# Attention of a hybrid encoder layer rebuilt: values with keys on partitions, meta tokens as a key row, one bias table

## The chip, the cores and the metric

One core of a Trainium2 chip runs the whole layer. The metric is the device time of one execution in microseconds, the median of the runs shown. TensorE multiplies matrices, VectorE (DVE in the profile) and ScalarE (ACT) work element by element, GpSimd (POOL) works element by element and issues transfers, SyncE (SP) issues transfers.

## The reference, cut to what matters

```python
h = concat(meta_tokens, x)                       # 16 meta tokens; x: 1024 and 512 tokens, 1024 features
q, k, v, B, C, xc, ga, gc = split(h @ w_in)
# 8 heads of 64; tokens lie on a grid 64 wide; each query sees a window of 8 rows x 16 columns and the 16 meta keys
p = softmax(concat(q @ k_meta, where(in_window, q @ k_window + rpb[dy, dx], -inf)))
att = (p_meta @ v_meta + p_window @ v_window) @ w_att_proj
conv = (B * conv3(C * xc)) @ w_conv_proj
h = LN1(ALPHA * h + (sigmoid(ga) * att + sigmoid(gc) * conv) @ w_out)
y = LN2(ALPHA * h + experts(h))                  # top 1 of 4 groups, then top 2 of 8 experts
```

Outputs of the meta tokens are dropped. All is float32.

## The kernel before

Every large product is made of three products of two-part operands: an operand is rounded by ScalarE (the "hi" part) and VectorE subtracts to get the rest (the "lo" part); TensorE then does hi x hi, hi x lo and lo x hi (L949 to L953). The attention's own products are plain float32, which TensorE issues as two records each; transposes are one record.

**project_qkv** (L86) goes through twelve blocks of 128 columns of w_qkv (four for queries, four for keys, four for values). A block is eight steps of four column parts (512, 352, 344, 344 tokens), three products each; ScalarE and VectorE copy the sums out and GpSimd stores the block, features on partitions, to DRAM.

**mixer** (L347) takes three tiles of 512 tokens: tiles 0 and 1 are the long sequence, tile 2 the short one. In each tile a first loop runs over four head pairs p. A pair has 48 "chunks": chunk (grp, k) is step k of 8 of the projection of one of six weight blocks (C, xc and B for two blocks of 128 channels), three products of 512 columns. Between the chunks a pair's four attention units are done, unit cb being 16 columns of the grid for both heads, 128 queries and 384 keys (12 grid rows x 32 columns). The generator attention_schedule (L318) gives one order that all engines follow, each in its own queue:

```python
    for cb in range(NCB):
        for step, gap in (("scores", 5), ("turn0", 3), ("turn1", 3)):
            yield step, cb
            for chunk in range(chunk, chunk + gap):
                yield "chunk", divmod(chunk, KD)
            chunk += 1
```

In "scores" TensorE does the values step of head 1 of the unit before, turns the unit's values from features on partitions to keys on partitions (L1000), and makes for each head the product of queries and keys, a product of an identity with a mask added to it (L1013), and the product with the meta keys (L1015). VectorE adds the bias, taken from a plane of the table, and finds the maximum (L795, L803, L811); ScalarE takes the exponential and its sum (L658). In "turn0" the probabilities of head 0 are turned (L983) and VectorE copies them to SBUF (L818); in "turn1" those of head 1, which ScalarE copies (L668). The values step (L965) has the probabilities as the stationary operand, so that outputs come with queries on partitions; ScalarE scales them by the reciprocal of the sum (L629), TensorE turns them back (L988), ScalarE and VectorE make the two parts (L634, L777).

In the same queues stand the chunks' own tasks. At k = 0 of a group ScalarE rounds the next weights (L605) and VectorE splits them (L753). At k = 1 of groups 2 and 5 VectorE does the convolution (L837 to L849). At k = 7 of groups 0 and 3 ScalarE copies bank 0 (L685), at k = 7 of groups 2 and 5 VectorE multiplies by the gate (L854).

Transfers: SyncE issues the weights, the keys (two transfers a pair) and the bias planes (eight a pair); GpSimd the queries and values, and copies queries (L561) and values (L564) into the order of the units. After the first loop come the merge, the output product, the first layer norm by subtiles of 128 tokens (moments L894, L588 and L590 on GpSimd for the reciprocal root, L908, the gain on GpSimd L593, L913) and the router.

**route** (L1141) sorts tokens to experts and **experts** (L1364) does them. Gathers of tokens are issued by GpSimd (L1456); after the first two it issues four small transfers that only count up semaphores (L1479).

## Time and profile before

| | us |
|---|---|
| median of 3 runs | 2470.23 (2468.72 to 2473.95) |
| the profiled execution, its own time | 2469.43 |
| its span, first to last instruction | 2467.9 |
| TensorE matmul busy | 2256.8 (91%) |
| VectorE busy | 1327.3 (54%) |
| ScalarE busy | 1020.7 (41%) |
| GpSimd busy | 308.4 (12%) |

The profile is of one execution. Times are microseconds from its first instruction; a line number such as L803 is one of the kernel; "out<-in" names the tiles written and read. "[1.82 <-DVE w_lo]" behind an entry is the idle time ahead of it on its engine and what ended it. "x4" merges entries. The clock is TensorE's granted clock as a share of 2.4 GHz.

### The profile page before, as it was taken

The numbers are of one execution on the slowest core, as the hardware profiler recorded it, in microseconds if no ns is written. First come the engines' busy times: TensorE is split into PE (matmuls) and PEld (weight loads), VectorE is DVE, ScalarE is ACT, GpSimd is POOL, SyncE is SP. The second block draws the span as 40 slices with busy tenths as digits, with TensorE's granted clock in tenths as the row PEclk, the third lists the DMA queues.
The fourth block names the chain that finished last, engine by engine and source line by source line (L and its number), as shares of the span: only waits on it lengthen the run. The fifth ranks groups of instructions, "written<-read, shape, count | busy, mean of one in ns | idle before, by whom it ended". The sixth has DMA issues, their size and how long they took to land. (4 is left out here: it accounts for less than half of the span.)

```text
span 2467.9 us, 37688 instructions
## 1 busy us (share of the span) xinstructions
PE 2256.8 (91%) x10782; PEld 1821.1 (74%) x10783; DVE 1327.3 (54%) x1979; ACT 1020.7 (41%) x1292; POOL 308.4 (12%) x357
## 2 busy tenths in 40 slices
PE   7996999999999999999999999956999999999910
PEld 6996777788777778877777788755888887887810
DVE  5330444433544443344444433466896768898648
ACT  3111344444323443441334344205775656777411
POOL 0001000000110000002000000111222212223223
PEclk9998999999979999998999999967999999999965
DMA  6323323233512232234223122228998879999845
GB/s 240 141 94 98 108 81 115 65 99 96 163 65 81 81 115 87 89 131 129 81 81 111 55 98 93 97 98 285 385 392 315 336 262 392 393 392 392 309 196 204
DMA packets 170156, 434.62 MB, mean 176 GB/s; under 512 B 13648, under 2 KB 13968, under 8 KB 169104
## 3 DMA queue, kind: packets, MB, share of 16 engines
q1 hardware_dynamic: 149488, 357.37, 41.9%
q0 software_dynamic: 16608, 63.12, 7.0%
q10 hardware_dynamic: 4032, 13.80, 1.4%
q8 instruction: 12, 0.20, 0.0%
q14 instruction: 16, 0.13, 0.0%
HBM read 393.25 MB, written 40.99 MB: 176 GB/s over the span
## 5 line engine op out<-in xcount | busy, mean ns | idle before, releaser
L1543 DVE TENSOR_TENSOR e_lo<-e_raw,e_hi 128x2048 fp32r<-128x2048 f32 x192 | 431.5, 2285 | 95.6 <-ACT e_hi L1493 89.0
L1493 ACT ACTIVATE e_hi<-e_raw 128x2048 fp32r<-128x2048 f32 x192 | 359.5, 1910 | 100.7 <-issue 70.4
L951 PE MATMUL bank<-x_hi,w_hi 128*128 128x512 f32 x960 | 394.8, 411 | 0.0
L753 DVE TENSOR_TENSOR w_lo<-w_raw,w_hi 128x1024 fp32r<-128x1024 f32 (+1 forms) x169 | 194.3, 1150 | 362.1 <-ACT w_hi L605 362.1
L952 PE MATMUL bank<-x_lo,w_hi 128*128 128x512 f32 x960 | 377.2, 393 | 0.0
L953 PE MATMUL bank<-x_hi,w_lo 128*128 128x512 f32 x960 | 376.8, 392 | 0.0
L1609 PE MATMUL e_ps<-e_hi,e_x_hi 128*128 128x512 f32 x576 | 232.9, 404 | 6.2 <-DVE e_x_lo L1550 5.8
L1610 PE MATMUL e_ps<-e_lo,e_x_hi 128*128 128x512 f32 x576 | 229.0, 398 | 0.0
L1611 PE MATMUL e_ps<-e_hi,e_x_lo 128*128 128x512 f32 x576 | 228.8, 397 | 0.0
L951 PEld LDWEIGHTS bank<-x_hi,w_hi 128*128 128x128 f32 x960 | 181.6, 189 | 41.4
L953 PEld LDWEIGHTS bank<-x_hi,w_lo 128*128 128x128 f32 x960 | 181.5, 189 | 40.5
L952 PEld LDWEIGHTS bank<-x_lo,w_hi 128*128 128x128 f32 x960 | 182.1, 190 | 31.4
L605 ACT ACTIVATE w_hi<-w_raw 128x1024 fp32r<-128x1024 f32 (+1 forms) x169 | 168.2, 995 | 61.5 <-PE bank L953 45.7
L1609 PEld LDWEIGHTS e_ps<-e_hi,e_x_hi 128*128 128x128 f32 x576 | 109.1, 189 | 35.6 <-issue 10.0
L1611 PEld LDWEIGHTS e_ps<-e_hi,e_x_lo 128*128 128x128 f32 x576 | 109.0, 189 | 26.7
L1610 PEld LDWEIGHTS e_ps<-e_lo,e_x_hi 128*128 128x128 f32 x576 | 109.3, 190 | 25.0
L1472 POOL DMA_INDIRECT y_rows<-e_y,e_out_index x36 | 66.2, 1838 | 474.3 <-DVE e_y L1586 474.3
L1609 PE MATMUL e_ps<-e_hi,e_h_hi 128*128 128x512 f32 x288 | 117.7, 409 | 6.8 <-DVE e_h_lo L1581 6.8
L1611 PE MATMUL e_ps<-e_hi,e_h_lo 128*128 128x512 f32 x288 | 114.7, 398 | 0.0
L1610 PE MATMUL e_ps<-e_lo,e_h_hi 128*128 128x512 f32 x288 | 114.6, 398 | 0.0
L658 ACT ACTIVATE prob<-sbias,small 128x400 f32<-128x400 f32 x96 | 60.5, 631 | 115.7 <-DVE small L811 100.8
L307 PE MATMUL qkv_ps<-rest_lo,qkv_w_hi 128*128 128x344 f32 (+1 forms) x288 | 93.3, 324 | 0.0
(269 smaller groups left out, 3876.4 us busy)
## 6 DMA issues: line engine op xcount, KB each, us to landing
e_raw<-in_w_e_gate SPq DMA_DIRECT2D x64, 1024.0 KB, 8.8
e_raw<-in_w_e_up SPq DMA_DIRECT2D x64, 1024.0 KB, 10.4
e_raw<-in_w_e_down SPq DMA_DIRECT2D x64, 1024.0 KB, 11.3
w_raw<-in_w_cxb SPq DMA_DIRECT2D x72, 512.0 KB, 3.4
w_raw<-in_w_gates SPq DMA_DIRECT2D x72, 512.0 KB, 3.3
c_y<-y_rows SPq DMA_DIRECT2D x24, 512.0 KB, 10.8
qkv<-qkv_res POOLq DMA_DIRECT2D x12, 776.0 KB, 3.5
bias<-in_bias_planes SPq DMA_DIRECT2D x96, 96.0 KB, 3.7
```

The costliest lines, as they stand in the source:

```text
L307: pe.matmul(ps, w_hi[:, s, w], low, start=False, stop=False)
L605: act.activation(w_hi[:, half % 2, 0:width], w_raw[:, half % 2, 0:width], ACT.Copy)\
L753: dve.tensor_tensor(w_lo[:, half % 2, 0:width], w_raw[:, half % 2, 0:width], w_hi[:, half % 2, 0:width].bitcast(F32), ALU.subtract).then_i ...
L951: pe.matmul(ps, w_hi[:, half % 2, w], hi, start=start, stop=False)
L952: pe.matmul(ps, w_hi[:, half % 2, w], lo, start=False, stop=False)
L953: return pe.matmul(ps, w_lo[:, half % 2, w], hi, start=False, stop=stop)
L1472: pool.indirect_dma_start(out=y_rows, in_=y[:, s, :], in_offset=None, out_offset=bass.IndirectOffsetOnAxis(ap=out_index[:, s:s + 1], axis=0))\
L1493: act.activation(hi[:, slot, :], raw[:, slot, :], ACT.Copy).then_inc(hi_ok[part], 1)
L1543: dve.tensor_tensor(lo[:, slot, :], raw[:, slot, :], hi[:, slot, :].bitcast(F32), ALU.subtract)\
L1609: pe.matmul(out[:, :], left_hi[:, t], hi[:, slot, w], start=(first and j == 0), stop=False)
L1610: pe.matmul(out[:, :], left_hi[:, t], lo[:, slot, w], start=False, stop=False)
L1611: last = pe.matmul(out[:, :], left_lo[:, t], hi[:, slot, w], start=False, stop=(last_k and j == 3))
```

## The change

The values are projected apart, with tokens on partitions: after the eight blocks of queries and keys, the whole w_v (512 columns) is loaded and split in four parts, and for 13 tiles of 128 tokens TensorE makes eight steps of three products of 512 columns; ScalarE copies the sums out, GpSimd stores rows to v_rows. In the mixer, values are loaded with keys on partitions for each unit, by transfers of up to four grid rows, and are turned no more. The 16 meta tokens are written into one further grid row of the keys, so that one product per head gives all scores; a table score_bias of (tile, pair, unit), made on the host, holds bias, mask and zeros for the meta keys. A tile has 11, 12 or 8 grid rows and the meta row: 384, 416 or 288 scores a head, in 3, 4 or 3 chunks of 128.

The schedule has three steps a unit, "scores", "turn" and "values", after 4, 5 and 3 chunks, for both heads at once. VectorE normalises the probabilities of both heads in the step "scores". The heads' probabilities are turned into two banks; VectorE copies head 0, ScalarE head 1. In the values step the values are the stationary operand, so that outputs come with features on partitions, head 0 in partitions 0 to 63 and head 1 in 64 to 127, and need no turning back.

GpSimd issues queries, keys, biases and values; SyncE only the weights and the tokens. The loop over tiles is written out on all engines. In the first layer norm the gain is part of VectorE's first instruction and the scaling by the reciprocal root part of its second; GpSimd still computes the root, and no longer applies the gain. The four small transfers of experts move into route, behind its iotas. The tasks at the chunks (rounding, split, convolution, copies) are not changed.

```diff
+def score_bias(rpb):
+    b = np.full((NT, HP, NCB, P, 2, KEY_MAX * KCOLS), NEG, np.float32)
+    by_pair = rpb.reshape(HP, 2, 2 * WIN_H - 1, 2 * WIN_W - 1)
     for t in range(NT):
+        rows = 16 if t < 2 else 8
         for r in range(ROWS_T):
+            row = ROW_FIRST[t] + r
+            rs = min(max(row - WIN_H // 2, 0), rows - WIN_H)
+            a, dy = rs - KEY_BASE[t], rs - row + WIN_H - 1
             for i in range(16):
                 for cb in range(NCB):
+                    col = cb * 16 + i
+                    ws = min(max(col - WIN_W // 2, 0), GRID - WIN_W)
+                    c, dx = ws - key_start(cb), ws - col + WIN_W - 1
+                    here = b[t, :, cb, r * 16 + i].reshape(HP, 2, KEY_MAX, KCOLS)
+                    here[:, :, a:a + WIN_H, c:c + WIN_W] = by_pair[:, :, dy:dy + WIN_H, dx:dx + WIN_W]
+                    here[:, :, KEY_ROWS[t], meta_at(cb):meta_at(cb) + NMETA] = 0.0
+    return b.reshape(NT * HP * NCB, P, 2, KEY_MAX * KCOLS)
...
+            for c in range(4):
+                if c < 2:
+                    sp.wait_ge(w_lo_ok, nblk + c + 1)
+                else:
+                    sp.wait_ge(v_lo_ok, c - 1)
+                sp.dma_start(w_raw[:, c % 2, :], a["w_v"][:, c * D:(c + 1) * D]).then_inc(v_raw_in[c % 2], 16)
+                if c < 2:
+                    load_edge(sp, FB - 2 + c, c, FB - 1 + c)
...
+            def v_high(c):
+                act.wait_ge(v_raw_in[c % 2], c // 2 * 16 + 16)
+                act.activation(v_hi[:, c * D:(c + 1) * D], w_raw[:, c % 2, :], ACT.Copy).then_inc(w_hi_ok, 1)
             high(2 * i + 1, i, 1)
             copy_out(2 * i, i, 0, 1.0)
+            v_high(0)
+            v_high(1)
             copy_out(2 * i + 1, i, 1, 1.0)
+            v_high(2)
+            v_high(3)
...
+            pe.wait_ge(v_lo_ok, 4)
+            for j in range(nv):
+                if j < 8:
+                    pe.wait_ge(ev_act, nblk + 1 + j // 4)
+                    pe.wait_ge(ev_dve, nblk + 1 + j // 4)
+                else:
+                    pe.wait_ge(v_out_ok, j - 7)
+                at = j * P if j < nv - 1 else NCOL - P
+                for k in range(KD):
+                    if at < TILE:
+                        high, low = x_hi[:, k, at:at + P], x_lo[:, k, at:at + P]
+                    else:
+                        high, low = (x[:, k, at - TILE:at - TILE + P] for x in (rest_hi, rest_lo))
+                    ps, w = bank[j // 4 % 2][j % 4][:, :], slice(k * DATT, (k + 1) * DATT)
+                    pe.matmul(ps, high, v_hi[:, w], start=(k == 0), stop=False)
+                    pe.matmul(ps, high, v_lo[:, w], start=False, stop=False)
+                    last = pe.matmul(ps, low, v_hi[:, w], start=False, stop=(k == KD - 1))
+                last.then_inc(w_used, 1)
...
-        for step, gap in (("scores", 5), ("turn0", 3), ("turn1", 3)):
-            yield step, cb
+        for gap, step in ((4, "scores"), (5, "turn"), (3, "values")):
             for chunk in range(chunk, chunk + gap):
                 yield "chunk", divmod(chunk, KD)
             chunk += 1
-    for step in ("drain_values", "drain_turn"):
-        yield step, NCB - 1
-        for chunk in range(chunk, chunk + 2):
-            yield "chunk", divmod(chunk, KD)
-        chunk += 1
+            yield step, cb
...
-        score, turned, outp = bank[3:5], bank[5], bank[6]
+        score, turned, outp = bank[3:5], (bank[5], bank[7]), bank[6]
...
+            def load_keys(t, p):
+                g = t * HP + p
+                pool.wait_ge(scores_ok, g * 2 * NCB + 1)
+                rows_t = KEY_ROWS[t] * GRID
+                pool.dma_start(key[:, 0:rows_t], qk[bass.ds(p + HP, 1), :, bass.ds(KEY_FIRST[t] * GRID, rows_t)]
+                               .rearrange("a p n -> p (a n)")).then_inc(key_in, 16)
+                for at in META_COLS:
+                    pool.dma_start(key[:, rows_t + at:rows_t + at + NMETA], qk[bass.ds(p + HP, 1), :, NTOK:NCOL]
+                                   .rearrange("a p n -> p (a n)")).then_inc(key_in, 16)
...
+            def load_bias(t, p, cb):
+                g = t * HP + p
+                if not isinstance(g, int) or g > 0:
+                    pool.wait_ge(max_ok, g * 2 * NCB - 2 * NCB + cb * 2 + 4)
+                pool.dma_start(bias[:, cb, :, 0:n_keys(t)],
+                               a["score_bias"][bass.ds(g * NCB + cb, 1), :, :, 0:n_keys(t)]
+                               .rearrange("a p h n -> p (a h) n")).then_inc(bias_in[cb], 16)
+            def load_values(t, p, cb):
+                g = t * HP + p
+                if not isinstance(g, int) or g > 0:
+                    pool.wait_ge(pv_ok, g * NCB - NCB + cb + 2)
+                for j in range(-(-KEY_ROWS[t] // 4)):
+                    n = min(4, KEY_ROWS[t] - 4 * j)
+                    first = (KEY_FIRST[t] + 4 * j) * GRID
+                    src = v_rows[first:first + n * GRID, bass.ds(p * P, P)].rearrange("(r c) d -> r c d", c=GRID)
+                    pool.dma_start(val[0:n * KCOLS, cb, j, :], src[:, key_start(cb):key_start(cb) + KCOLS, :])\
+                        .then_inc(val_in[cb], 16)
+                j, at = KEY_ROWS[t] // 4, KEY_ROWS[t] % 4 * KCOLS + meta_at(cb)
+                pool.dma_start(val[at:at + NMETA, cb, j, :], v_rows[NTOK:NCOL, bass.ds(p * P, P)])\
+                    .then_inc(val_in[cb], 16)
+            def load_pair(t, p):
+                load_query(t, p)
+                for cb in range(NCB - 1):
+                    load_bias(t, p, cb)
+                    load_values(t, p, cb)
+                load_keys(t, p)
+                load_bias(t, p, NCB - 1)
+                load_values(t, p, NCB - 1)
...
+            dve.memset(key[:, :], 0.0).then_inc(const_ok, 1)
+            dve.memset(val[:, :, 2:4, :], 0.0).then_inc(const_ok, 1)
...
+                    def normalise(cb, h):
                         u2 = (g * NCB + cb) * 2 + h
                         dve.wait_ge(exp_ok, u2 + 3)
                         dve.reciprocal(rsum[:, h:h + 1], ssum[:, h:h + 1]).then_inc(sum_ok, 1)
+                        dve.wait_ge(sum_ok, u2 + 3)
+                        dve.tensor_scalar(prob[:, h, 0:n_keys(t)], prob[:, h, 0:n_keys(t)], rsum[:, h:h + 1], None,
+                                          ALU.mult).then_inc(prob_ok, 1)
...
+                            normalise(at, 0)
+                            normalise(at, 1)
+                        elif step == "turn":
                             unit = g * NCB + at
+                            dve.wait_ge(turn_ok, unit + 2)
+                            dve.wait_ge(pv_ok, unit + 1)
+                            dve.tensor_copy(prob_t[:, 0, 0:n_chunks(t) * P], turned[0][:, 0:n_chunks(t) * P])\
+                               .then_inc(prob_t_ok[0], 1)
...
+                    dve.scalar_tensor_tensor(rows[:, s, :], rows[:, s, :], mom[:, s, 0:1], ln_g[:, :],
+                                             ALU.subtract, ALU.mult).then_inc(gain_ok, 1)
+                def offset(s):
                     dve.wait_ge(rstd_ok, t * SUB_T + s + 1)
                     dve.wait_ge(gain_ok, t * SUB_T + s + 1)
+                    dve.scalar_tensor_tensor(rows[:, s, :], rows[:, s, :], mom[:, s, 2:3], ln_b[:, :],
+                                             ALU.mult, ALU.add).then_inc(h_ok, 1)
...
+                            pe.wait_ge(key_in, g * 48 + 48)
                             pe.wait_ge(q_cut_ok, g + 2)
+                            pe.wait_ge(max_ok, unit * 2 + 2)
                             for h in range(2):
                                 hh = slice(h * DH, (h + 1) * DH)
+                                pe.matmul(score[h][:, 0:n_keys(t)].rearrange("p (r c) -> p r c", c=KCOLS),
+                                          q_cut[hh, at * P:(at + 1) * P],
+                                          grid(key[hh, :])[:, 0:KEY_ROWS[t] + 1, key_start(at):key_start(at) + KCOLS],
                                           start=True, stop=True).then_inc(scores_ok, 1)
+                        elif step == "turn":
+                            for h in range(2):
+                                pe.wait_ge(prob_ok, unit * 2 + h + 3)
+                                pe.wait_ge(prob_t_ok[h], unit + 1)
+                                for j in range(n_chunks(t)):
+                                    last = pe.transpose(turned[h][:, j * P:(j + 1) * P], prob[:, h, j * P:(j + 1) * P],
+                                                        ident[:, :])
+                            last.then_inc(turn_ok, 1)
+                        elif step == "values":
+                            pe.wait_ge(val_in[at], val_landed(t, p))
+                            pe.wait_ge(o_lo_ok, unit + 1)
                             pe.wait_ge(prob_t_ok[0], unit + 2)
+                            pe.wait_ge(prob_t_ok[1], unit + 2)
+                            for j in range(n_chunks(t)):
+                                for h in range(2):
+                                    hh = slice(h * DH, (h + 1) * DH)
+                                    last = pe.matmul(outp[hh, 0:P], val[:, at, j, hh], prob_t[:, h, j * P:(j + 1) * P],
+                                                     start=(j == 0), stop=(j == n_chunks(t) - 1))
+                            last.then_inc(pv_ok, 1)
...
+            primed = (*ahead["xg_in"], *ahead["y_out"])
+            for j, s in enumerate(primed):
+                pool.dma_start(ahead["scrap"][:, j:j + 1], a["ln"][0:1, 0:1]).then_inc(s, 16)
+            for s in primed:
+                pool.wait_ge(s, 16)
...
-            for j, s in enumerate((*xg_in, *y_out)):
-                pool.dma_start(scrap[:, j:j + 1], a["ln"][0:1, 0:1]).then_inc(s, 16)
```

## Rows read from the trace of the kernel before

**Rows 1.** Busy time of one head pair: us (entries), TensorE's clock, transfers.

```profile
core 0: us, PE busy (x) PEld busy (x) DVE busy (x) ACT busy (x) POOL busy (x), PEclk, DMA share, GB/s
...
306.97:365.83 58.86, 58.86 (x300) 44.53 (x299) 27.57 (x80) 23.43 (x48) 3.99 (x8) 1.00 0.29 85
```

**Rows 2.** TensorE's waits, whole run: who, for whom, us in total, times, longest.

```profile
PE bank L1000 <- POOL v_cut L564: 19.1, 1, 19.1
...
PE e_ps L1601 <- DMA e_scrap<-in_ln: 16.0, 1, 16.0
...
PE bank L1081 <- DVE w_lo L879: 5.5, 3, 1.8
...
PE bank L1095 <- DVE rows L913: 1.2, 1, 1.2
```

**Rows 3.** TensorE in order of time, unit 2 of the first pair: start, us, what.

```profile
277.71 0.28 PE L1015 MATMUL bank<-key,q_cut 64*128 64x16 f32 x1
...
277.72 0.59 PE L1011 MATMUL bank<-key,q_cut 64*128 64x384 f32 x1
...
278.14 0.48 PE L1011 MATMUL bank<-key,q_cut 64*128 64x384 f32 x1
...
279.15 0.50 PE L951 MATMUL bank<-x_hi,w_hi 128*128 128x512 f32 x1
...
282.68 0.60 PE L983 MATMUL bank<-ident,prob 128*128 128x128 f32 x4
...
283.12 0.27 PE L988 MATMUL bank<-ident,o_rows 128*128 128x128 f32 x1
...
285.74 0.78 PE L975 MATMUL bank<-vkeys,prob_t 128*128 128x64 f32 x6
...
286.45 0.43 PE L977 MATMUL bank<-vmeta,prob_t 16*128 16x64 f32 x2
```

**Rows 4.** All engines in order of time, a later unit with a convolution.

```profile
324.70 0.62 DVE L803 CUSTOM_DVE_ANT_1 sbias<-bank,bias,small 128x384 f32<-128x384 f32 x1
...
325.36 0.15 DVE L811 TENSOR_SCALAR small<-small 128x1 f32<-128x1 f32 x1
...
325.68 0.63 ACT L658 ACTIVATE prob<-sbias,small 128x400 f32<-128x400 f32 x1 [0.62 <-DVE small L773]
...
328.25 0.69 DVE L818 COPY prob_t<-bank 128x512 f32<-128x512 f32 x1 [2.65 <-PE bank L983]
...
328.76 1.06 ACT L605 ACTIVATE w_hi<-w_raw 128x1024 fp32r<-128x1024 f32 x1
...
329.85 1.23 DVE L753 TENSOR_TENSOR w_lo<-w_raw,w_hi 128x1024 fp32r<-128x1024 f32 x1 [0.66 <-ACT w_hi L605]
...
331.00 0.68 DVE L837 TENSOR_TENSOR u<-c_sb,bank 128x512 f32<-128x512 f32 x1
...
332.34 0.55 DVE L845 TENSOR_SCALAR y<-u,conv_wb_sb 128x512 f32<-128x512 f32 x1
...
333.95 0.75 DVE L849 SCALAR_TENSOR_TENSOR y<-u,conv_wb_sb,y 128x512 f32<-128x512 f32 x1 [0.15 <-DVE y L849]
```

**Rows 5.** Clock in stretches after idle gaps, columns as in rows 1.

```profile
243.65:253.50 9.85, 9.85 (x24) 5.47 (x25) 2.65 (x11) 4.31 (x8) 1.93 (x5) 0.50 0.80 250
...
641.00:646.00 5.00, 5.00 (x22) 4.04 (x23) 3.80 (x4) 2.31 (x3) 0.00 (x0) 1.00 0.79 246
...
1106.80:1110.10 3.30, 3.30 (x9) 2.55 (x8) 2.13 (x3) 1.15 (x2) 0.00 (x0) 0.51 0.91 314
```

**Rows 6.** Evictions a block apart, and the first split weights of the mixer.

```profile
207.58 0.95 ACT L198 ACTIVATE qkv_res<-qkv_ps 128x512 f32<-128x512 f32 x2 [15.10 <-PE qkv_ps L308]
...
224.58 0.95 ACT L198 ACTIVATE qkv_res<-qkv_ps 128x512 f32<-128x512 f32 x2 [16.04 <-PE qkv_ps L308]
...
239.81 1.22 DVE L753 TENSOR_TENSOR w_lo<-w_raw,w_hi 128x1024 fp32r<-128x1024 f32 x1 [14.29 <-ACT w_hi L605]
```

**Rows 7.** GpSimd before the first expert: gather, then priming transfers.

```profile
1667.17 1.12 POOL L1456 DMA_INDIRECT e_xg<-h_rows,e_index  x1 [0.90 <-POOL e_index L1453]
...
1671.96 2.14 POOL L1479 DMA_DIRECT2D e_scrap<-in_ln  x4
```

More of the change, by code:

```diff
@@ L183, in _ @@
                 pool.wait_ge(stored[s], 16 * (nblk // 2) + 16)
+            for j in range(nv):
+                pool.wait_ge(v_out_ok, j + 1)
+                at = j * P if j < nv - 1 else NCOL - P
+                first = 0 if j < nv - 1 else P - NMETA
+                pool.dma_start(v_rows[at + first:at + P, :], v_out[j % 6][first:P, :]).then_inc(v_stored[j % 6], 16)
+            for s in range(6):
+                pool.wait_ge(v_stored[s], 16 * len(range(s, nv, 6)))
         @block.scalar
@@ L281, in _ @@
                 dve.tensor_copy(edge[:, :, slot], u_cols[:, :, col]).then_inc(edge_ok, 1)
-            with dve.Fori(FB // 2, nblk // 2 - 1) as i:
-                for s in range(2):
-                    low(i * 2 + s + 1, i + s, 1 - s)
-                    copy_out(i * 2 + s, i, s, 1.0)
-            i = nblk // 2 - 1
-            low(2 * i + 1, i, 1)
-            copy_out(2 * i, i, 0, 1.0)
-            copy_out(2 * i + 1, i, 1, 1.0)
         @block.tensor
@@ L327, in attention_schedule, with val_landed @@
             chunk += 1
-    for step in ("drain_values", "drain_turn"):
-        yield step, NCB - 1
-        for chunk in range(chunk, chunk + 2):
-            yield "chunk", divmod(chunk, KD)
-        chunk += 1
+            yield step, cb
 NPAIR = N_CXB // HP
+def val_landed(t, p):
+    per = [-(-KEY_ROWS[j] // 4) + 1 for j in range(NT)]
+    return 16 * (sum(per[:t]) * HP + per[t]) + p * 16 * per[t]
 def o_block(t, p, cb):
@@ new lines, in load_pair @@
+            def load_pair(t, p):
[6 more added lines that the diff above has]
+                load_values(t, p, NCB - 1)
+            load_query(0, 0)
+            pool.wait_ge(const_ok, 3)
+            load_keys(0, 0)
+            for cb in range(NCB):
+                load_bias(0, 0, cb)
+                load_values(0, 0, cb)
@@ L575, in _ @@
+            for t in range(NT):
+                if t:
+                    pool.wait_ge(w_used, t * N_TILE + 2)
+                if n_chunks(t) * P > n_keys(t):
+                    pool.memset(prob[:, :, n_keys(t):n_chunks(t) * P], 0.0).then_inc(pad_ok, 1)
+                else:
+                    pool.sem_inc(pad_ok, 1)
                 with pool.Fori(1, HP) as p:
@@ L618, in _ @@
             act.dma_start(ln_b[:, :], a["ln"][1:2, :].broadcast_to([P, D])).then_inc(const_in, 16)
-            with act.Fori(0, NT) as t:
+            for t in range(NT):
                 n0 = t * N_TILE
@@ L763, in _ @@
             low(0, 0)
-            with dve.Fori(0, NT) as t:
+            dve.memset(key[:, :], 0.0).then_inc(const_ok, 1)
+            dve.memset(val[:, :, 2:4, :], 0.0).then_inc(const_ok, 1)
+            for t in range(NT):
                 n0 = t * N_TILE
@@ L880, in _ @@
                        .then_inc(w_lo_ok, 1)
[L881 removed]
+                if t < NT - 1:
                     x_low(t)
@@ L992, in _ @@
                         if step == "scores":
-                            if at:
-                                values(at - 1, 1)
-                            pe.wait_ge(key_in, (g + 1) * 32)
+                            pe.wait_ge(key_in, g * 48 + 48)
                             pe.wait_ge(q_cut_ok, g + 2)
-                            pe.wait_ge(v_cut_ok, unit + 2)
-                            pe.wait_ge(prob_t_ok[1], unit + 1)
-                            for j in range(NKEY // P):
-                                last = pe.transpose(turned[:, j * P:(j + 1) * P],
-                                                    v_cut[:, at * NKEY + j * P:at * NKEY + (j + 1) * P], ident[:, :])
@@ L1390, in experts @@
         dest_ok = sem("e_dest_ok")
-        xg_in = [sem(f"e_xg_in{s}") for s in range(2)]
+        xg_in, y_out = ahead["xg_in"], ahead["y_out"]
         xt_ok = sem("e_xt_ok")
@@ L1804, in encoder @@
                 "h": late.enter_context(nc.sbuf_tensor("c_h_ahead", [P, AHEAD, D], F32)),
+                "scrap": late.enter_context(nc.sbuf_tensor("e_scrap", [1, 4], F32)),
+                "xg_in": [late.enter_context(nc.semaphore(f"e_xg_in{s}")) for s in range(2)],
+                "y_out": [late.enter_context(nc.semaphore(f"e_y_out{s}")) for s in range(2)],
                 "ln_in": late.enter_context(nc.semaphore("c_ln_in")),
```

357 lines of the change are left out of this document (115 added, 242 removed).

## Prediction

> **What bounds the kernel now.** I read the busy time by stretches first, then TensorE's waits, then the order of time inside one unit. One head pair of the mixer's first loop takes 58.86 us, and TensorE is busy for all of it at clock 1.00, while VectorE works 27.6 us, ScalarE 23.4 and GpSimd 4.0 of it [rows 1]. So in the twelve pairs each microsecond of TensorE work removed is a microsecond gained, until another queue is late. The list of waits shows where TensorE does stand still: 19.1 us once before the first pair, 16.0 us once before the first expert, and little else [rows 2]. Everything outside these places, the merge, the output product and the expert rounds, is not touched.
>
> In the unit the reader is to see four prices [rows 3]. A float32 product over 384 columns is issued as two records 0.42 apart (277.72 to 278.14). A product of head 1 begins at 277.72, 10 ns behind a product of head 0 that reads the other 64 partitions (277.71): the two halves of the array work side by side. Four transposes take 0.44 (282.68 to 283.12), 0.11 each. Six records of 64 columns take 0.71 (285.74 to 286.45), 0.118 each. And five chunks of the projection take 3.53 (279.15 to 282.68).
>
> **The attention's work on TensorE.** A pair holds 48 chunks; at 3.53 for five, and with three entries per unit, they are 34.2 us. The other 24.7 us of the 58.86 are attention, 296 us in twelve pairs. Afterwards a unit has three steps. Scores: one product per head, no mask product, no meta product, no turning of values; the two heads use different partitions, so I take them side by side: two records of 0.42 and an entry, 0.90 for 384 columns, by the same line 0.95 for tile 1 (416) and 0.75 for tile 2 (288). Turn: six, eight, six transposes: 0.66, 0.88, 0.66. Values: a record with 128 moving columns lies on the line between 64 (0.118) and 384 (0.42), at 0.18; there are two records for each of 3, 4, 3 chunks of keys and each head. The heads write the two halves of the output partitions. No row shows a product of 64 output partitions, so the price has two ends: side by side 1.08, 1.44, 1.08; one after the other 2.16, 2.88, 2.16. I take side by side, as the nearest row is the pair of products 10 ns apart. Units then cost 2.64, 3.27, 2.49; sixteen of each 134 us. The gain before any stall is 296 - 134 = 162, say **-160**; with the values one after the other it is 58 less.
>
> The Trainium skill, "TensorE: Matmul & The Clock Gate", Part 3, The mechanism, says that a weight load overlaps matmuls in flight only when its row group differs; the two halves of the values step share all rows. By that rule the values go one after the other, and 58 us come back; the trace agrees for the row halves (277.71 and 277.72) and shows no column halves.
>
> **Where the cover fails.** Before, the two heads of a unit were staggered, so the copy of the turned probabilities of head 0 on VectorE (L818) stood ahead of the convolution in its queue. Now each unit waits in one line, and in VectorE's queue the copy of head 0 stands behind everything that the schedule puts between "scores" and "turn". In units 1 and 3 of each pair these are the weight split of chunk 16 (40) and the whole convolution of chunk 17 (41). I walk this queue with the rows, T = 0 at the end of the scores [rows 4]. The bias-and-maximum of head 0 starts 0.15 after; it takes 0.66 to the next instruction (324.70 to 325.36) and the negation 0.15 and a gap, 0.89 a head: head 1 is done at 1.85. ScalarE's exponential of head 1 runs 1.95 to 2.67 (0.63 and the read of its sum). ScalarE's rounding of the weights comes behind it: 1.06, to 3.7. VectorE has meanwhile normalised both heads (L845's 0.55 is the nearest row), by about 3.45, so the turn at 3.53 is just covered; if not, it would cost 0.1 or so a unit. Then the split from 3.76 (1.15 to the next), the convolution from 4.9 (331.00 to 334.70, 3.6 to the next), and the copy (0.69 for 512 columns, 0.55 for 384): done near 9.2. TensorE has gone through five chunks (3.53), the turn (0.7 to 0.9) and three chunks (2.16): it is at the values at 6.4 to 6.6 and **stands 2.8 us**. There are 24 such units: 67 us. In units 0 and 2 only a copy of bank 0, a rounding and a split stand ahead: the same walk gives 6.6 against 6.4, 0.2 a unit, 5 us. Together **+72**, between 40 and 85 (if the convolution began before the exponentials it would be less; a later start of the maximum makes it more). ScalarE's copy of head 1, the outputs and the split low part wait behind nothing of that size.
>
> **The clock.** Of the three idle gaps of about 1.8 before the output products [rows 2], the one of tile 1 was followed by 3.30 us at 0.51, that is 1.2 GHz instead of 2.4, with 9 matmuls where 14 fit; the one of tile 0 was not (1.00 from 641) [rows 5]. After the 19.1 us gap the clock was 0.50 for 9.85 us [rows 5]. A gap of 2.8 lies between: I count a fall in four of five, 1.6 us lost each: **+31**, between 0 and 40.
>
> **The projection.** A block of weights took 17.00 us (207.58 to 224.58) [rows 6], the four of the values 68.0. Now 13 tiles of rows with 24 products of 512 columns at 0.23 to 0.235 are 73: +5. TensorE then also waits for the last weight quarter: eviction 0.95, two roundings of 1.06 behind it on ScalarE, a split of 1.23, with lags 4.6 us idle, and about 2 for the clock. **+12**, between 5 and 14.
>
> **The first pair.** The 19.1 us end with GpSimd's cutting of values, gone now. What is late next are the first split weights (239.81 + 1.22 = 241.0 against 243.65) [rows 6], so -2.6; the last store is 16 rows instead of 776 KB, estimated -2.5. But the keys are now loaded by GpSimd behind the clearing of the tiles on VectorE, which stands behind that split: the first scores, four chunks in, wait about 1. **-4**, between -8 and +1.
>
> **GpSimd's queue.** Keys and biases move from SyncE (2 and 8 transfers a pair) to GpSimd (3 and 4), values from 2 to 16: 24 issues at 0.54 (2.14 for four) [rows 7] are 13 us of a pair's 50, with the copy of the queries the only other work. Loads of unit 2 wait for its values step and stand ahead of the next keys; from there to the next scores over 10 us remain, so I price this at 0; SyncE's weights only gain.
>
> **Layer norm and priming.** The gain goes from GpSimd to VectorE, and only the last wait of the last tile, 1.2 us [rows 2], and a little of the others can go: **-2**, 0 to -3. The four priming transfers were issued at 1671.96, 4.8 behind the first gather (1667.17) on the same queue [rows 7], and TensorE waited for the first of them; then the gather is late next: **-4**, 0 to -5. The loop over the tiles is written out, which I price at 0, within 3 either way.
>
> **Sum.** -160 + 72 + 31 + 12 - 4 - 2 - 4 = -55. The profiled execution took 2469.4 us, 0.8 under the median of 2470.2; the forecast is **2415 us**.
>
> **Rivals.** (1) The values halves go one after the other: +58, 2473, no change. The row of 10 ns speaks against, that it shows row halves only speaks for. (2) The array's halves serve one head after the other in scores as well: a further 0.84 in 48 units (+40), of which the earlier maximum of head 0 gives back 0.8 in 24 (-20): 2493, slower. It decides from the point at which two halves take about 1.7 times one. Against it is the same row; for it, that the product beside the long one had 16 columns. (3) The clock holds through the stalls: 2384. For it are two of the three gaps of 1.8. (4) VectorE's queue is not late, because the waits between its small instructions shrink or the split comes earlier: no stalls and no falls, 2312. Against it is the strict order of the queue.
>
> **How the numbers follow.** The forecast has 48% (its own range 2395 to 2445, from the stall's bounds), rival 1 18%, rival 2 12%, rival 3 12%, rival 4 10%. A measurement here tells about 0.2%, 5 us, from no change. The range leaves out rival 4 and most of rival 2: 2378 to 2485. Faster: nearly all of the forecast, rivals 3 and 4, a third of rival 1: 0.75; same 0.06; slower 0.19.
>
> **What would show it.** In the profile after: scores of the two heads starting within some ns; value products of the two heads overlapping, a values step near 1.1 us (rival 1: 2.2); TensorE's largest wait at the values step on the copy of the turned probabilities, 24 times near 2.8, and none in rival 4; stretches of 1.2 GHz after them; pairs of 51 to 55 us; one wait near 4.6 before the value projection. It is wrong if TensorE waits for keys, biases or values in the pairs, which would mean that GpSimd's queue, priced at nothing, is the bound.

## The result, and the profile after

| | us |
|---|---|
| before, median of 4 runs | 2469.47 (2467.83 to 2473.95) |
| after, median of 4 runs | 2353.26 (2348.26 to 2359.43) |
| ratio | 0.9528, interval 0.9502 to 0.9554 |
| the profiled execution of after, its own time | 2348.26 |
| its span | 2346.7 (before 2467.9) |

The kernel became faster, as forecast, but by 116 us in place of 55; 2353 lies below the range. Two lines of the page after, busy time and clock:

```profile
PE 2088.2 (89%) x10014; PEld 1680.4 (72%) x10015; DVE 1349.5 (58%) x1877; ACT 954.3 (41%) x1137; POOL 430.8 (18%) x539
...
PEclk9999899999999999999999999769999999999955
```

TensorE's matmul time fell by 169 us, GpSimd's work rose by 122, and the span fell by 121: some 47 us of what TensorE no longer does have become waiting. The profiled execution is the shortest of the four, 5 us under the median. Where the time went is read by stages. After, busy time in stretches (columns as in [rows 1]): the value projection; then for each tile the first loop with the merge, and the tile's end from the output product to the next tile's first chunk (for tile 2, to the router's ranks).

```profile
160.31:234.19 73.88, 73.64 (x312) 59.69 (x312) 5.27 (x12) 7.41 (x13) 6.51 (x12) 0.98 0.11 44
245.24:607.67 362.43, 337.35 (x1600) 262.02 (x1601) 173.56 (x351) 129.73 (x207) 80.41 (x125) 0.97 0.41 129
607.67:669.00 61.33, 56.36 (x289) 46.48 (x288) 39.69 (x47) 16.41 (x22) 9.80 (x10) 1.00 0.37 126
669.00:1037.64 368.64, 349.45 (x1697) 272.36 (x1697) 174.54 (x349) 137.74 (x211) 60.18 (x96) 0.96 0.35 114
1037.64:1098.91 61.27, 56.35 (x289) 46.48 (x288) 39.77 (x47) 16.48 (x22) 9.82 (x10) 1.00 0.36 126
1098.91:1446.89 347.98, 330.02 (x1600) 258.58 (x1601) 167.35 (x349) 132.26 (x211) 40.52 (x63) 0.99 0.33 106
1446.89:1524.61 77.72, 62.97 (x290) 52.76 (x289) 42.91 (x64) 12.37 (x19) 14.01 (x29) 0.83 0.13 49
```

The same stretches of before: loops 392.42, 392.53 and 392.63, tile ends 72.12, 70.96 and 75.71. So the loops gave 98.5 us, and two tile ends gave 10.8 and 9.7, of which the prediction had 2 at most. This is the first of those tile ends before the change:

```profile
636.07:708.19 72.12, 65.00 (x290) 54.24 (x288) 37.71 (x47) 16.00 (x21) 15.17 (x14) 0.85 0.41 129
```

The same work took TensorE 65.00 us at a mean clock of 0.85 and now 56.36 at 1.00. These 61.3 are the best that any run below shows: with this layer norm and no work added, twelve of sixteen tile ends of tiles 0 and 1 fall to 0.50 behind the router products and take 63.6 to 69.5.

TensorE's waits after (columns as in [rows 2]) show the stall at the values step that the prediction named, the first split weights of the mixer, the gather ahead of the first expert (16.0 in [rows 2]), the first keys, and the last value weights:

```profile
PE bank L1047 <- DVE prob_t L873: 55.9, 24, 2.7
...
PE bank L1008 <- DVE w_lo L812: 11.3, 1, 11.3
...
PE e_ps L1621 <- DMA e_xg<-h_rows,e_index: 10.3, 1, 10.3
...
PE bank L1027 <- DMA key<-qk: 5.4, 1, 5.4
...
PE qkv_ps L398 <- DVE qkv_v_lo L340: 4.4, 1, 4.4
```

Inside a unit (TensorE after, in order of time, columns as in [rows 3]) the reader sees both heads' scores (269.09 less 268.25: 0.84), the six turns (0.57), the gap, and the twelve records of the values step (278.73 less 277.93: 0.80; a record is one issue to TensorE, two make a float32 product).

```profile
268.25 0.92 PE L1027 MATMUL bank<-key,q_cut 64*128 64x384 f32 x4
269.09 0.50 PE L1008 MATMUL bank<-x_hi,w_hi 128*128 128x512 f32 x1
...
272.65 0.82 PE L1036 MATMUL bank<-ident,prob 128*128 128x128 f32 x6
273.22 0.48 PE L1008 MATMUL bank<-x_hi,w_hi 128*128 128x512 f32 x1
...
277.93 0.88 PE L1047 MATMUL bank<-prob_t,val 128*64 128x128 f32 x12 [2.41 <-DVE prob_t L873]
278.73 0.50 PE L1008 MATMUL bank<-x_hi,w_hi 128*128 128x512 f32 x1
```

And VectorE in the same unit: bias and maximum of both heads, the last normalising, the split, the convolution's first instruction, and only then the copy that TensorE waits for (they answer to [rows 4]).

```profile
269.29 0.56 DVE L860 CUSTOM_DVE_ANT_0 sbias<-bank,bias 128x384 f32<-128x384 f32 x1 [3.05 <-PE bank L1027]
...
271.92 0.63 DVE L835 TENSOR_SCALAR prob<-prob,small 128x384 f32<-128x384 f32 x1
272.68 1.23 DVE L812 TENSOR_TENSOR w_lo<-w_raw,w_hi 128x1024 fp32r<-128x1024 f32 x1
273.82 0.68 DVE L890 TENSOR_TENSOR u<-c_sb,bank 128x512 f32<-128x512 f32 x1
...
277.32 0.55 DVE L873 COPY prob_t<-bank 128x384 f32<-128x384 f32 x1
```

Of the clock: of the 24 gaps, 11 were followed by some 3 us at 0.50 (1.2 GHz), 13 were not. Two stretches 2 us behind the end of such a gap, columns as in [rows 1], the first not fallen, the second fallen:

```profile
279.93:281.93 2.00, 2.00 (x10) 1.41 (x11) 1.68 (x2) 0.81 (x2) 2.00 (x4) 1.00 0.19 38
...
304.41:306.41 2.00, 2.00 (x6) 1.62 (x5) 1.87 (x2) 0.77 (x1) 2.00 (x4) 0.50 0.19 46
```

From gap to gap half a pair of tile 0 takes 24.51 us without such a stretch (326.09 to 350.60) and 26.06 with one (300.03 to 326.09): a fall costs 1.55.

### The profile page after: what moved, and what is told of

Read it like the earlier page. It is cut to its first block and busy times, and to the rows that moved or that the text cites. A ratio compares the mean times of both kernels' runs of the same rounds, so it can differ in the third digit from the quotient of the medians.

```text
span 2346.7 us, 35022 instructions
## 1 busy us (share of the span) xinstructions
PE 2088.2 (89%) x10014; PEld 1680.4 (72%) x10015; DVE 1349.5 (58%) x1877; ACT 954.3 (41%) x1137; POOL 430.8 (18%) x539
## 5 line engine op out<-in xcount | busy, mean ns | idle before, releaser
L1008 PE MATMUL bank<-x_hi,w_hi 128*128 128x512 f32 x960 | 399.5, 416 | 12.7 <-DVE w_lo L812 11.3
L1009 PE MATMUL bank<-x_lo,w_hi 128*128 128x512 f32 x960 | 383.2, 399 | 0.0
L1010 PE MATMUL bank<-x_hi,w_lo 128*128 128x512 f32 x960 | 383.2, 399 | 0.0
L1494 POOL DMA_INDIRECT y_rows<-e_y,e_out_index x36 | 66.6, 1850 | 474.5 <-DVE e_y L1606 474.5
L628 POOL DMA_DIRECT2D val<-v_rows x128 | 88.6, 697 | 259.4 <-PE bank L1047 258.0
L722 ACT ACTIVATE prob<-sbias,small 128x384 f32<-128x384 f32 (+2 forms) x96 | 57.6, 600 | 193.4 <-DVE small L865 180.3
L671 POOL TENSOR_SCALAR mom<-mom 128x1 f32<-128x1 f32 x12 | 14.8, 1237 | 639.2 <-DVE mom L957 639.2
L860 DVE CUSTOM_DVE_ANT_0 sbias<-bank,bias 128x384 f32<-128x384 f32 (+2 forms) x96 | 51.4, 535 | 112.7 <-PE bank L1027 83.2
```

The source lines that it names most:

```text
L628: pool.dma_start(val[0:n * KCOLS, cb, j, :], src[:, key_start(cb):key_start(cb) + KCOLS, :])\
L1008: pe.matmul(ps, w_hi[:, half % 2, w], hi, start=start, stop=False)
L1009: pe.matmul(ps, w_hi[:, half % 2, w], lo, start=False, stop=False)
L1010: return pe.matmul(ps, w_lo[:, half % 2, w], hi, start=False, stop=stop)
L1494: pool.indirect_dma_start(out=y_rows, in_=y[:, s, :], in_offset=None, out_offset=bass.IndirectOffsetOnAxis(ap=out_index[:, s:s + 1], axis=0))\
```

## The experiments

All times are medians, and all edits are made to the changed kernel unless it says otherwise. "Loops" and "tile ends" are the stretches of the section above, read from one profiled execution of each kernel.

**1. The convolution behind the copy.**

```diff
-                            if k == 1 and grp % 3 == 2:
+                            if k == 5 and grp % 3 == 2:
                                 dve.wait_ge(w_used, n + 2)
```

> The changed kernel with one edit: the convolution on VectorE stands at step 5 of its group in place of step 1, so behind the copy of head 0's turned probabilities in VectorE's queue, no longer ahead of it. Theory (the stall is this queue): the 24 waits of TensorE at the values step, 55.9 us in all, go, and with them the 11 stretches at clock 0.50 that followed 11 of the 24 gaps (the period from gap to gap is 26.06 with such a stretch and 24.51 without, so 1.55 each, 17 us): 2353 - 56 - 17 = 2280. Rival (the wait only moves: the bias and maximum of the next unit now stand behind the convolution): some 2 us of new wait at the next turn, 2330 to 2353.

Measured: 2298.22, ratio to before 0.9305 (0.929 to 0.9321), 55 less than after. The 24 waits at the values step are gone; what took their place is small:

```profile
PE bank L1036 <- DVE prob L835: 8.2, 11, 1.3
```

So the stall was this queue. The rival holds for 8.2 us: the convolution now delays some units' bias and maximum. Between the profiled executions (2348.3 and 2297.6) 22 of the 73 us fail to come: these 8.2, some 5 spread over other places, and 9.5 in two tile ends, 65.9 and 66.2 in place of 61.3, at a clock of 0.91 and 0.90:

```profile
587.50:653.40 65.90, 60.96 (x289) 50.62 (x287) 39.67 (x47) 16.38 (x22) 9.79 (x10) 0.91 0.35 117
```

Nothing in these tile ends was edited.

**2. The split behind the copy, the convolution ahead of it.**

```diff
-                            if k == 0:
+                            if k == (5 if grp % 3 == 2 else 0):
                                 low(n + 1, grp + 1)
```

> The changed kernel with one edit: the weight split of the groups that hold the convolution stands at step 5 in place of step 0, so behind the copy of head 0's turned probabilities; the convolution stays ahead of it. Theory (the gap is the sum of what stands in VectorE's queue ahead of the copy): each gap loses the split's 1.15 us, 2.4 becomes 1.25, 28 us in all, and a wait of some 0.2 for the split appears at the next group, 5 us in 24 places; falls of the clock stay or go: 2353 - 23 = 2330, down to 2313 if all eleven falls go. Rival (the convolution begins when its own inputs are ready and not when the split ends): gaps stay at 2.4, 2353 to 2358.

Measured: 2315.93, ratio 0.9364 (0.9342 to 0.9387). The 24 waits are there and shorter, 20.1 us in all, with the new wait for the split behind them:

```profile
PE bank L1047 <- DVE prob_t L873: 20.1, 24, 1.1
PE bank L1008 <- DVE w_lo L812: 16.5, 17, 11.2
```

The gap lost 1.5 us on the mean (2.33 to 0.84) and not 1.15. In the first of these units it lost 1.35: the split's 1.14, and 0.2 in which the split had waited for ScalarE's rounding (it began 0.76 behind the start of the last normalising, the convolution in its place begins 0.55 behind). The rest is not taken apart. None of the 24 gaps, 0.5 to 1.1 long, was followed by a stretch at 0.50.

**3. Work in the gaps.**

```diff
                         elif step == "values":
+                            if at % 2:
+                                for k in range(12):
+                                    pe.matmul(outp[:, P:512], w_hi[:, at // 2, 0:P], x_hi[:, k % KD, 0:384], start=True, stop=True)
```

> The changed kernel with added work: in the values steps of units 1 and 3 TensorE does twelve products of 384 columns (some 0.17 us each by the 0.23 of one of 512, 2.07 in all) into columns of the output bank that nobody reads, and only then waits. The gaps of 2.4 us stay in time, but TensorE is busy in most of each. Theory (the eleven falls of the clock come from these gaps): no stretch at 0.50 is left in the pairs, 2353 - 17 = 2336. Rival (the falls have another cause): 2353 or a little above.

Measured: 2342.56, ratio 0.9476 (0.9453 to 0.9498). No stretch at 0.50 follows a gap, and the three loops are 16.6 us shorter together (357.5, 358.3 and 346.6), as expected: the falls come from the gaps. But the tile ends of the profiled execution took 68.9 and 69.5 and gave most of it back there; by the medians 11 us are left.

**4. The values head by head.**

```diff
-                            for j in range(n_chunks(t)):
-                                for h in range(2):
+                            for h in range(2):
+                                for j in range(n_chunks(t)):
```

> The changed kernel with one edit: in the values step all products of head 0 come first and then all of head 1, so that neighbours write the same half of the output partitions. Theory (the two halves run side by side when they are neighbours: twelve records take 0.80 us): the step takes 1.4 to 1.6 us, 48 units by 0.7 is +34, 2387. Rival (the halves go one after the other in either order and a record is simply shorter than I priced): 2353.

Measured: 2377.3, ratio 0.9627 (0.9608 to 0.9645). The loops grew by 16.6 us together; the rest is again tile ends (66.6 and 69.1). The step takes 1.08 (264.73 less 263.65) where it took 0.80:

```profile
263.65 1.14 PE L1047 MATMUL bank<-prob_t,val 128*64 128x128 f32 x12
264.73 0.50 PE L1008 MATMUL bank<-x_hi,w_hi 128*128 128x512 f32 x1
```

The records' own starts say more. In the first 0.18 us of the step the changed kernel begins four records, this one two (L1047 alone, first the changed kernel, then this one; columns PE busy, PEld busy, clock, transfers):

```profile
264.49:264.67 0.18, 0.17 (x4) 0.17 (x6) 1.00 0.63 159
...
263.65:263.83 0.18, 0.17 (x2) 0.18 (x3) 1.00 0.66 139
```

In the changed kernel all 48 steps start their records in pairs, one of each head, at full clock 6 to 7 ns apart and 0.109 from pair to pair, behind a first 0.160. So the output halves run fully side by side, and a record costs 0.109. Head by head, the records of head 0 start 0.109 apart until those of head 1 begin among them, 0.275 into this step: this order overlaps in part too, so its 1.08 is not the price of no overlap. Twelve records in line would take about 1.45 (an estimate: 0.160, ten times 0.109, and the 0.20 from the last start to the next chunk).

**5 and 6. The layer norm's part undone in the new kernel, and done alone in the old one.** The edit of the first; the second is its reverse, made in the kernel before.

```diff
+                    pool.tensor_tensor(rows[:, s, :], rows[:, s, :], ln_g[:, :], ALU.mult).then_inc(gain_ok, 1)
...
-                    dve.scalar_tensor_tensor(rows[:, s, :], rows[:, s, :], mom[:, s, 0:1], ln_g[:, :],
-                                             ALU.subtract, ALU.mult).then_inc(gain_ok, 1)
+                    dve.wait_ge(rstd_ok, t * SUB_T + s + 1)
+                    dve.tensor_scalar(rows[:, s, :], rows[:, s, :], mom[:, s, 0:1], mom[:, s, 2:3],
+                                      ALU.subtract, ALU.mult).then_inc(norm_ok, 1)
...
```

> The changed kernel with the layer norm's part undone: the gain is on GpSimd again, and VectorE waits for the root before its first instruction. Two tile ends (output product to the first chunk of the next tile) took 72.1 and 71.0 us in the kernel before and 61.3 twice in the changed one; 1.85 of that is the gap ahead of the first router products, 8.9 is time at clock 0.50. Theory A (the gap makes the clock fall, so the layer norm's part is worth about 10 a tile end): tile ends of 71 to 72, 2353 + 20 = 2373. Theory B (the part is worth its gap alone; whether the clock falls in a tile end is settled by something else, as three of the kernels run so far, with the new layer norm, have tile ends of 66 to 69): the gap comes back, tile ends anywhere from 63 to 72, and the time is 2353 + 4 to 2353 + 10.

> The kernel before with only the layer norm's part of the change done. Theory A: the gap of 1.85 ahead of the first router products of tiles 0 and 1 goes and the clock holds, 2470 - 20 = 2450. Theory B: the gap goes, the clock falls at one of the later gaps of 0.83: 2470 - 4 = 2466, down to 2460 where it falls later.

Measured: undone 2369.95, ratio 0.9594 (0.9579 to 0.9608), 17 more than after, tile ends 71.4, 71.9 and 76.2. Done alone 2456.57, ratio 0.9946 (0.9928 to 0.9964), 12 less than before, tile ends 63.6, 68.3 and 71.5. Theory A is nearer in the first, and the second lies between A and B: the part is worth 12 to 17 us, more than its gaps and less than the 20 that the best tile ends suggest. Of the four tile ends of tiles 0 and 1 with the old layer norm, three have an idle gap of about 1.8 ahead of the first router products; tile 1 of the kernel before has 0.2 there and 1.3 ahead of the second. All four take 71 to 72. In the sixteen of the eight kernels with the new one and no work added there (this section's 7 and 8 among them) no gap at the router products is above 0.83, and the stretch takes 61.3 to 69.5: the clock stayed at 1.00 behind the router products in four of them (those of the changed kernel and of experiment 8) and fell in twelve.

**7. The four small transfers behind the gathers again.**

```diff
-            for j, s in enumerate(primed):
-                pool.dma_start(ahead["scrap"][:, j:j + 1], a["ln"][0:1, 0:1]).then_inc(s, 16)
...
             gather(1, 0, 1)
+            for j, s in enumerate((*xg_in, *y_out)):
+                pool.dma_start(ahead["scrap"][:, j:j + 1], a["ln"][0:1, 0:1]).then_inc(s, 16)
```

> The changed kernel with one part undone: the four small transfers stand behind the first two gathers again. Theory: TensorE's wait before the first expert is by the last of them again, 16.0 in place of 10.3, 2353 + 6 = 2359. Rival (the gathers were the wait all along): 2353.

Measured: 2360.89, ratio 0.9567 (0.9554 to 0.958), 7.6 more than after. The wait is by the transfers again, 15.7 against 10.3, which is 5.4 of it:

```profile
PE e_ps L1619 <- DMA e_scrap<-in_ln: 15.7, 1, 15.7
```

**8. Four edits together.** Experiment 1, y's low part a chunk later, the clearing of the tiles ahead of the first split, and the value weights split ahead of the last eviction:

```diff
-                            if grp == 3 and k == 3:
+                            if grp == 3 and k == 4:
                                 y_low(0)
...
-            low(0, 0)
             dve.memset(key[:, :], 0.0).then_inc(const_ok, 1)
             dve.memset(val[:, :, 2:4, :], 0.0).then_inc(const_ok, 1)
+            low(0, 0)
...
+            v_high(2)
+            v_high(3)
             copy_out(2 * i + 1, i, 1, 1.0)
-            v_high(2)
-            v_high(3)
...
```

> The changed kernel with four edits: the convolution at step 5 of its group as in the run that moved it; y's low part one chunk later, so that the bias and maximum of unit 2 stand ahead of it; the clearing of the key and value tiles ahead of the first weight split, so that the first keys are loaded earlier (a wait of 5.4 in the changed kernel, 3.9 in that run); and all four parts of the value weights split before the eviction of the last key block (a wait of 4.4). Theory: against the 2298 of the moved convolution, -4 for the keys, -4 for the value weights, -2 to -4 of its 8.2 us of waits at the turn: 2287. Rival (each wait taken away is given back by the clock, as the tile ends of the moved convolution were 4.6 us longer than the changed kernel's): 2298.

Measured: 2290.04, ratio 0.9286 (0.9274 to 0.9298). The mixer starts 7 us earlier than in experiment 1, and the waits for keys and value weights are gone. The low part's move brought nothing: the waits at the turn are 11.0, one of them, 2.6 long, in the first unit, which now comes sooner.

**9 and 10. Work in the gaps of the tile ends,** in the kernel of experiment 5 (eight products ahead of the first router products) and in that of experiment 8 (none there):

```diff
+                def busy(n):
+                    for _ in range(n):
+                        pe.matmul(bank[6][:, 0:P], ident[:, :], ident[:, :], start=True, stop=True)
                 def route_logits(s):
                     c = t * SUB_T + s
+                    if s == 0:
+                        pe.wait_ge(res_step, t * 8 + 4)
+                    busy(4 if s else 8)
...
+                if t < NT - 1:
+                    busy(3)
```

> The run with the old layer norm (tile ends of 71.4 and 71.9, median 2370) with added work: TensorE makes products of the identity with itself, which nobody reads, in the idle gaps of the three tile ends: eight ahead of the first router products (the gap of 1.78), four ahead of each later one (0.83), three ahead of the next tile (0.73), at some 0.2 each by the 0.09 a record of the values step. Theory (the layer norm's part is worth its gap of 1.8 and, through the idle time, the clock): the clock holds, tile ends of 61.3 + 1.8 = 63, two of them 17 less: 2370 - 17 = 2353. Rival (the clock falls there for another reason): 2370 or a little above.

> The combined version (median 2290, its profiled execution 2281.6 with tile ends of 61.3 and 62.8) with the same added work in the tile ends, none ahead of the first router products, where there is no gap. Theory (the executions of one kernel differ by where the clock falls, and in the tile ends it falls because TensorE idles 0.83 four times): tile ends of 61 to 62 in each execution, median 2283. Rival: 2290, as what differs lies in other places.

Measured: with the old layer norm 2356.03, ratio 0.9538 (0.9525 to 0.9551), 14 less than experiment 5, tile ends 66.5 and 66.3. Between the profiled executions (2373.0 and 2356.7) these two give 10.5 us and the loops most of the rest: their beginnings in tiles 1 and 2 no longer run at 0.50, and the pairs have two falls fewer. The first tile end of experiment 5:

```profile
608.60:680.00 71.40, 64.65 (x289) 53.94 (x288) 37.72 (x47) 16.40 (x22) 15.21 (x14) 0.86 0.31 108
```

and the same one with the gaps filled:

```profile
608.97:675.51 66.54, 63.09 (x335) 53.38 (x334) 37.64 (x47) 16.25 (x22) 15.23 (x14) 0.97 0.34 116
```

Of the combined version 2269.19, ratio 0.9192 (0.918 to 0.9205): 21 less than without the filling and 84 less than the changed kernel. Its five executions lie within 4.5 us of each other (2268.25 to 2272.74), where those of the combined version lie within 15, and the mean granted clock is 0.959 or 0.960 in each, where it was 0.946 to 0.955. The tile ends are 61.3, 62.8 and 71.1, at clock 1.00 in the first:

```profile
574.83:636.12 61.29, 59.54 (x320) 49.96 (x318) 39.78 (x47) 16.48 (x22) 9.79 (x10) 1.00 0.37 126
```

The profiled execution of experiment 8, the shortest of its five, had 61.3, 62.8 and 77.4. Against that one the filling changed only tile 2's end (6.3 us), and the loops are 5 us shorter, as those of tiles 1 and 2 no longer begin at 0.50; what the longer executions lost in the tile ends no trace shows. I expected 2283: tile 2's end was not in that sum. This version adds work that nobody reads and is still the fastest of all.

## Why the prediction was wrong

The forecast was -55, the span fell by 121 (the medians by 116).

| step of the sum | forecast | measured | from |
|---|---|---|---|
| attention on TensorE | -160 | -170 | pairs less their gaps and falls |
| stalls | +72 | +56 | list of waits |
| clock in the pairs | +31 | +17 | 11 falls by 1.55 |
| value projection | +12 | +9 | its end at 233.95, before 224.54 |
| first pair | -4 | -2 | mixer 11.3 behind the projection, before 19.1; 5.4 for keys |
| layer norm (tile ends) | -2 | -18.5 | stretches, +2.0 in tile 2 among them; by experiments 5 and 6 -17 and -12 |
| small transfers | -4 | -6 | gather 10.3, before 16.0 |
| beginnings of the loops | 0 | -7 | the remainder |

**Four steps carry the miss, and the layer norm's is the one that left something out: the clock behind an old gap.** The stalls were 16 us too dear, the clock in the pairs 14, the attention's work 10, and the layer norm brought 10 to 16 more than its 2. "The gain goes from GpSimd to VectorE, and only the last wait of the last tile, 1.2 us [rows 2], and a little of the others can go" counted the waits of TensorE at their own length and put the clock behind them at nothing. The list of waits before has two more lines at the router products, and VectorE stood still for GpSimd's gain. The last line is the stretch from the first router products of tile 0 to the end of that tile (columns as in [rows 1], so the clock is 0.52):

```profile
PE bank L1107 <- ACT h_t L721: 8.2, 9, 1.3
...
PE bank L1107 <- issue: 2.1, 2, 1.9
678.83 1.23 DVE L913 TENSOR_TENSOR rows<-rows,ln_b 128x1024 f32<-128x1024 f32 x1 [1.69 <-POOL rows L593]
686.00:708.00 22.00, 18.74 (x88) 17.48 (x88) 7.73 (x11) 2.59 (x7) 5.46 (x6) 0.52 0.23 83
```

In tile 0 a gap of 1.85 stood ahead of the first router products, which the list gives to no engine ("issue"): VectorE, which had waited 1.69 for GpSimd's gain and 1.07 for its root, reached the copy of the turned rows late. In tile 1, where TensorE came later, the gap was 0.20 there and 1.30 ahead of the second router products, behind an instruction of VectorE (L913 at 1152.08) that had waited 1.06 for GpSimd's gain. Behind these gaps the clock was at 0.50 to the end of the tile. Experiments 5, 6 and 9 bear it out from three sides: undone +17, alone -12, and 14 of the 17 come back when only idle time is filled. The sign and the mechanism (VectorE no longer waits for GpSimd) were right, the size was off six to nine times, because the clock was priced at the new stalls alone and not at the old gaps that the change removes. That both tile ends of the profiled execution held 1.00 to their end was luck beyond that, as twelve of the other fourteen did not.

**The clock in the pairs was half of what I priced.** A fall costs 1.55 to 1.6, as I had it; eleven came and not nineteen. Experiment 3 confirms the 17 us by taking them away (16.6 in the loops). Neither the forecast's "four of five" nor rival 3 (the clock holds) gave the count, and it stays unexplained: gaps of 2.1 to 2.8 were followed by a fall 11, 12, 14, 11 and 12 times of 24 in five kernels of this case.

**The stall's place and cause were right, its size was 2.4 and 2.1 (2.7 once), not 2.8.** The walk along VectorE's queue held to 0.4: the end of the normalising came at 3.46 from the end of the scores (3.45 forecast), the convolution at 4.7 (4.9), the end of the copy at 8.8 (9.2). The 0.4 to 0.7 that I had too much, 24 times, are 11 us. Part of it was in the sum: 4.9, 3.6 and 0.55 are 9.05, and I took 9.2. The further 0.2 in units 0 and 2, the other 5 of the 16, came nowhere: in unit 0 the copy was done just as TensorE arrived. Rival 4 is refuted, and experiment 1 shows the queue to be the cause.

**Attention on TensorE came within 7%.** A pair of tile 0 without falls takes 49.0 (twice 24.5), less its gaps of 4.8 it is 44.2; the same for tiles 1 and 2 gives 46.1 and 43.6, against 58.86 before. Units are therefore 2.50, 2.98 and 2.36 (2.64, 3.27, 2.49 forecast). The halves of the values step run side by side, as I took them. Too dear was the record: 0.109 and not the 0.18 of the line between 64 and 384 columns. The step takes 0.80, 1.02 and 0.80 where I had 1.08, 1.44 and 1.08, which is 15 us in all; the rest of the units gave 6 of them back. Rival 1 is refuted by the records' starts, 6 to 7 ns apart. It would have cost some 35 us (an estimate: 6, 8 and 6 further records of 0.109 in line, sixteen units each) where I priced 58; the order of experiment 4, which overlaps in part, costs 16.6. Rival 2 is refuted: 0.84 for the scores of both heads, whose records start 6 to 7 ns apart too. The Trainium skill, "TensorE: Matmul & The Clock Gate", Part 3, The mechanism, lets a weight load overlap matmuls in flight only when its row group differs. The trace does not agree: the records of both heads use all rows, and in the step at 264.50 a weight load starts 1 ns behind a matmul (264.658 and 264.657). The Trainium skill, "TensorE: Matmul & The Clock Gate", "Why this matters for your kernels", has small outputs in distinct column groups run concurrently. The trace agrees for two halves, by the same 6 to 7 ns.

**The rest held.** Projection, first pair and small transfers came within 3 us each, the wait of 4.4 for the last value weights (4.6 forecast) included; that for the keys was 5.4 where I had 1, and that for the first split weights 11.3 where I had 14 (19.1 less 5.1). GpSimd's queue, priced at nothing, made no wait in any pair but the first. In the remaining 7 us I read the beginnings of the loops of tiles 1 and 2, which ran at 0.50 for 9.5 and 10.3 us before (from 708.2 and 1171.7) and for 3.2 and 3.4 now (from 669.0 and 1098.9), behind the faster tile ends: at half the clock that is 6.6 us. This is read from the traces, and no run takes it apart.

## What to carry to other kernels

Before you price a removed wait at its own length, look at the granted clock behind it: here a gap of 1.85 us went and one of 1.3 became 0.83, and each tile end became 6 to 11 us shorter. Where an engine's order is written out by hand, walk the queue of each engine that the critical one waits for, and put long work that nobody waits for (a convolution) behind the short copy that somebody does. When a removed wait does not bring its length, compare the stages that were not edited, since the clock may have given it back there; filling the idle time with products that nobody reads both shows this and, here, pays.

## What the runs showed of the hardware that I had not expected

The clock fell after about half of the gaps of 2.1 to 2.8 us in the pairs (60 of 120 in five kernels), and after none of 24 gaps of 0.5 to 1.1 there; but in the tile ends it also fell behind gaps of 0.83 (the 65.9 us at 0.91 of experiment 1, and eleven others). What tells the two places apart was not tried. Executions of one kernel differed by up to 15 us, and by 4.5 once the gaps of the tile ends were filled. Two neighbouring float32 products that write the two halves of the output partitions run side by side: their records start 6 to 7 ns apart and a pair of them takes the 0.109 of one, so that twelve take 0.80 alternating; head by head they overlap only in part and take 1.08.
